# Layer 0's first projections row by row, chunk 1 ahead of the loop, adaptive modulation from iteration 0, w_out scaled on ScalarE

## The edit

Layer 0's start is reordered and three jobs are moved.

- The norm of duo 0 (iterations -4 and -3) is pulled into the stretch in which the ada tiles arrive: ScalarE's square at tile 8, its Ln and Exp at tile 14, TensorE's sum at tile 12, GpSimd's part right behind the issue of w_in.
- Every row block of w_in has a semaphore of its own in layer 0. `pe_begin` takes row block k, as soon as it is there, through all seven projections of chunk 0, in seven PSUM banks (`FIRST`). Then come the low rank part, the running sum, the transposes and three of the seven projections of chunk 1 (q and k of retention, both V parts), all ahead of iteration 0. The loop of TensorE starts at 0 in layer 0, and skips there what was done. Scores of chunk 0 wait for ScalarE to have read the two gate banks.
- The modulation columns are used and loaded from iteration 0 (`mods`), one iteration later than before; they are finished in steps of four.
- ScalarE scales the five w_out tiles, at the end of the same iterations, in both layers; GpSimd does not any more.
- SyncE starts its w_out and x stream when row block 6 has landed, not the last; x of duos 4 to 7 wait for `v_h` 2 to 5 each.

The diff, cut to its core:

```diff
     def mods(l, t):
-        a = QN[l] + 3 * (t + 1)
-        return range(a, min(a + 3, QN[l + 1])) if t >= -1 else range(0)
+        a = QN[l] + 3 * t
+        return range(a, min(a + 3, QN[l + 1])) if t >= 0 else range(0)
...
-        e.wait_ge(d_win.sem, 128)
+        e.wait_ge(d_winr[KC - 2].sem, 16)
...
-                e.wait_ge(g_wo.sem, nn(5 * l + i - 1))
+                e.wait_ge(a_wo.sem, nn(5 * l + i - 1))
                 d_wst[i % 2].up(e.dma_start(out=wst[i % 2], in_=w_out[l][k * 128:(k + 1) * 128, :]), 16)
             if l == 0:
                 for i in range(4, 8):
+                    e.wait_ge(v_h.sem, i - 2)
                     sp_x(e, i)
         for i in range(8):
...
         for k in range(KC):
             pool_win(e, 0, k)
+        pool_iter(e, 0, -4)
+        pool_iter(e, 0, -3)
...
-        d_win.up(e.dma_start(out=Win[:, k, :], in_=wiv[:, k, :]), 16)
+        (d_winr[k] if l == 0 else d_win).up(e.dma_start(out=Win[:, k, :], in_=wiv[:, k, :]), 16)
...
-        if -1 <= t <= 1:
-            for i in ((0, 1), (2, 3), (4,))[t + 1]:
-                k = WSC[i]
-                sc = col(("pscale", l), k, 1) if k < 2 else col(("gng", l), k - 5, 1)
-                e.wait_ge(d_wst[i % 2].sem, 16 * ((3, 2)[i % 2] * l + i // 2 + 1))
-                g_wo.up(e.tensor_scalar(Wout[:, k, :], wst[i % 2], sc, None, ALU.mult))
...
             for jc in range(16):
+                if jc == 12:
+                    e.wait_ge(v_cst.sem, 1)
+                    pe_iter(e, l, -3)
                 e.wait_ge(v_lo.sem, jc + 1)
...
-            e.wait_ge(v_cst.sem, 1)
-            pe_iter(e, l, -4)
-            pe_iter(e, l, -3)
+            pe_begin(e)
         else:
             e.wait_ge(v_dn.sem, 32)
-        for t in range(-2, 18):
+        for t in range(0 if l == 0 else -2, 18):
             pe_iter(e, l, t)
+
+    def pe_begin(e):
+
+        e.wait_ge(v_h.sem, 1); e.wait_ge(a_ln.sem, 1)
+        for k in range(KC):
+            if k == 6:
+                e.wait_ge(g_sqs.sem, 2)
+                p_st.up(e.matmul(ps[7][:, 0:256], onesb, sqs, start=True, stop=True))
+            e.wait_ge(d_winr[k].sem, 16)
+            for c0, c1, bank, done in FIRST:
+                ins = e.matmul(ps[bank][:, 0:c1 - c0], hT[:, 0, k, 0:128], Win[:, k, c0:c1], start=(k == 0), stop=(k == KC - 1))
+                if k == KC - 1 and done is not None:
+                    done.up(ins)
+        e.wait_ge(a_ln.sem, 2)
+        pe_ga(e, 0, ps[7])
+        e.wait_ge(d_small.sem, 144); e.wait_ge(v_zero.sem, 1)
+        e.wait_ge(a_ga.sem, 1)
+        p_gl.up(e.matmul(ps[6][:, 256:448], gaT[:, 0:128], wa2b, start=True, stop=True))
+        e.wait_ge(v_rb.sem, 1)
+        pe_proj(e, 1, 256, 640, 5, p_qkr)
+        pe_cs(e, 0, ps[7], 0)
+        e.wait_ge(d_cbt.sem, 16)
+        pe_tr(e, 0)
+        e.wait_ge(a_v.sem, 1)
+        pe_proj(e, 1, 640, 1024, 2)
+        pe_proj(e, 1, 1792, 2176, 3, p_v)
+
+    def pe_ga(e, du, bank):
+        for k in range(KC):
+            j = k % 4
+            ins = e.matmul(bank[32 * j:32 * j + 32, 0:256], Win[:, k, 2176:2208], hT[:, du % 2, k, :], start=(k < 4), stop=(k >= 4))
+        p_ga.up(ins)
+
+    def pe_tr(e, n):
+        e.wait_ge(a_u.sem, n + 1); e.wait_ge(v_rot.sem, n + 1); e.wait_ge(v_qkg.sem, n + 1)
+        for q in range(8):
+            ins = e.transpose(T6[:, q, :], qkt[:, 2 * q:2 * q + 2, :], ident)
+        p_tr.up(ins)
...
+            if g == 0:
+                e.wait_ge(a_sgr.sem, 1); e.wait_ge(a_sgg.sem, 1)
...
-                pe_mod(e, MODPS(i - QN[l]), modring[i % 3], cact)
+                pe_mod(e, MODPS(i), modring[i % 3], cact)
...
-            pe_cs(e, n)
+            if g > 0:
+                pe_proj(e, c, 256, 640, 5, p_qkr)
+            pe_cs(e, n, ps[6], 192)
 
             e.wait_ge(a_sgr.sem, n); e.wait_ge(a_sgg.sem, n)
             if 13 <= t:
                 e.wait_ge(a_n2ln.sem, 8 * l + t - 12)
-            pe_proj(e, c, 640, 1024, 2)
-            pe_proj(e, c, 1792, 2176, 3, p_v)
+            if g > 0:
+                pe_proj(e, c, 640, 1024, 2)
+                pe_proj(e, c, 1792, 2176, 3, p_v)
 
...
+    FIRST = ((256, 640, 5, p_qkr), (640, 1024, 2, None), (1792, 2176, 3, p_v), (0, 256, 6, p_u), (1408, 1792, 4, p_qkg),
+             (1024, 1408, 0, p_gr), (2192, 2576, 1, p_gg))
...
+            if jc == 8:
+                act_iter(e, 0, -4)
+            if jc == 14:
+                e.wait_ge(v_cst.sem, 1)
+                act_iter(e, 0, -3)
...
+        if st_duo(t - 1) is not None and n != 0:
+            act_rstd(e, 8 * l + st_duo(t - 1))
         if in_c(t):
             e.wait_ge(p_cs.sem, n + 1); e.wait_ge(v_qkg.sem, n); e.wait_ge(g_R.sem, nn(n - 1))
-            e.activation(ebn[:, 0:192], ps[6][:, 192:384], AF.Exp, bias=lnscc, scale=1.0)
-            e.activation(ebn[:, 192:384], ps[6][:, 192:384], AF.Exp, scale=-1.0)
-            a_eb.up(e.activation(G[:, c % 2, 2:4], ps[6][:, 384:386], AF.Exp))
+            cs = ps[7][:, 0:194] if n == 0 else ps[6][:, 192:386]
+            e.activation(ebn[:, 0:192], cs[:, 0:192], AF.Exp, bias=lnscc, scale=1.0)
+            e.activation(ebn[:, 192:384], cs[:, 0:192], AF.Exp, scale=-1.0)
...
+            a_sgr.up(e.activation(sg[:, c % 2, 0:384], ps[0 if n == 0 else 2][:, 0:384], AF.Silu))
+        if g == -2:
+            act_rstd(e, 1)
+            e.wait_ge(d_tab.sem, 32)
...
+            a_ga.up(e.activation(gaT, ps[7 if g == -2 else 5][:, 0:256], AF.Identity, bias=gbi, scale=gsc))
...
+        if -1 <= t <= 1:
+            for i in ((0, 1), (2, 3), (4,))[t + 1]:
+                k = WSC[i]
+                sc = col(("pscale", l), k, 1) if k < 2 else col(("gng", l), k - 5, 1)
+                e.wait_ge(d_wst[i % 2].sem, 16 * ((3, 2)[i % 2] * l + i // 2 + 1))
+                a_wo.up(e.activation(Wout[:, k, :], wst[i % 2], AF.Identity, scale=sc))
+
+    def act_rstd(e, du):
+        e.wait_ge(p_st.sem, du + 1); e.wait_ge(a_rstd.sem, du)
+        if du == 1:
+            a_ln.up(e.activation(lnv, ps[7][:, 0:256], AF.Ln, bias=epsc, scale=1.0))
+        else:
+            a_ln.up(e.activation(lnv.rearrange("p (b t) -> p b t", b=2), S01, AF.Ln, bias=epsc, scale=1.0))
+        e.wait_ge(a_ln.sem, du + 1); e.wait_ge(g_n1.sem, du)
+        a_rstd.up(e.activation(rstd, lnv, AF.Exp, scale=-0.5))
...
-            dve_iter(e, l, -4)
+            e.wait_ge(a_trig.sem, 2)
...
-            if t == 1 and l == 0:
-                mod_finish(e, l, 16, 24, ps[7][:, 384:392])
+            if g in (1, 2):
+                e.wait_ge(p_mod.sem, 16 + 4 * t)
+                mod_finish(e, 0, 12 + 4 * t, 16 + 4 * t, ps[7][:, 380 + 4 * t:384 + 4 * t])
```

More of the change, by code:

```diff
@@ L310, in build @@
     modsum = RM.alloc(48 * 4, F32)
-    TB_ = Bump(nb0, nb0 + 8192)
+    TB_ = Bump(RC, RC + 8192)
     posf = TB_.alloc(16 * 4, F32)
@@ L324, in build @@
     d_xin = [Tally(nc, "d_xin_%d" % i) for i in range(8)]
+    d_winr = [Tally(nc, "d_winr_%d" % i) for i in range(KC)]
     d_win = Tally(nc, "d_win"); d_wout = Tally(nc, "d_wout"); d_small = Tally(nc, "d_small"); d_wst = [Tally(nc, "d_wst_%d" % i) for i in range(2)]
@@ L703, in pe_wo, with pe_cs @@
         p_wo.up(ins)
-    def pe_cs(e, n):
+    def pe_cs(e, n, bank, o):
         e.wait_ge(a_spb.sem, n + 1)
-        e.matmul(ps[6][:, 192:384], tri, spb[:, :, 0:48], start=True, stop=True)
+        e.matmul(bank[:, o:o + 192], tri, spb[:, :, 0:48], start=True, stop=True)
         for q in range(2):
-            ins = e.matmul(ps[6][:, 384 + q:385 + q], spb[:, 2 * q:2 * q + 2, :], one32, start=True, stop=True)
+            ins = e.matmul(bank[:, o + 192 + q:o + 193 + q], spb[:, 2 * q:2 * q + 2, :], one32, start=True, stop=True)
         p_cs.up(ins)
@@ L827, in pe_iter @@
         if in_c(t):
-            e.wait_ge(a_u.sem, n + 1); e.wait_ge(v_rot.sem, n + 1); e.wait_ge(v_qkg.sem, n + 1)
-            for q in range(8):
-                ins = e.transpose(T6[:, q, :], qkt[:, 2 * q:2 * q + 2, :], ident)
-            p_tr.up(ins)
+            pe_tr(e, n)
             e.wait_ge(a_v.sem, n + 1)
@@ L837, in pe_iter @@
             if t == -2:
-                e.wait_ge(d_win.sem, 128 * (l + 1))
+                e.wait_ge(d_win.sem, 128)
             e.wait_ge(v_h.sem, 8 * l + ga_duo(t) + 1)
@@ L841, in pe_iter @@
             e.wait_ge(v_rb.sem, nn(n + 1 if in_c(t) else 0))
-            for k in range(KC):
-                j = k % 4
-                ins = e.matmul(ps[5][32 * j:32 * j + 32, 0:256], Win[:, k, 2176:2208], hT[:, ga_duo(t) % 2, k, :], start=(k < 4), stop=(k >= 4))
-            p_ga.up(ins)
+            pe_ga(e, ga_duo(t), ps[5])
         if in_t(t):
@@ L1059, in act_iter @@
                 e.wait_ge(v_zero.sem, 1)
-            a_e1.up(e.activation(spb[:, :, 0:48], ps[6][:, 0:192].rearrange("p (h d) -> p h d", h=4), AF.Exp, scale=-1.0))
+            gl = ps[6][:, 256:448] if n == 0 else ps[6][:, 0:192]
```

(27 more changed lines are left out.)

20 lines of the change are left out of this document (7 added, 13 removed).

## The program it belongs to

```
mod = silu(c) @ W_ada + b_ada          -> shift1, scale1, gate1, shift2, scale2, gate2
h = RMSNorm(x) * (1 + scale1) + shift1
proj = h @ w_in                        2576 columns: pooling input, retention q k v gate, GLA q k v a gate
A: causal pooling over windows 2/4/8/16, B: retention in chunks of 128, C: gated linear attention in chunks
x = x + gate1 * (concat(A * pool_scale, B, C * gla_norm_g) @ w_out)
h = RMSNorm(x) * (1 + scale2) + shift2
u = conv3(h @ w_up);  x = x + gate2 * ((silu(g) * a) @ w_down)
```

## Baseline

| | us |
|---|---|
| median of 3 runs | 1612.91 |
| range of the 3 runs | 1612.03 to 1614.49 |
| profiled execution, its own time | 1613.86 |
| its span, slowest core (core 7) | 1612.7 |
| fastest core of that execution | 1597.0 |
| TensorE busy | 1485.2 (92%) |
| VectorE busy | 1031.5 (64%) |
| GpSimd busy | 792.8 (49%) |
| ScalarE busy | 765.7 (47%) |

### Profiler output for the unedited kernel

The page is one execution under the profiler, slowest core; times in us unless marked ns, Lnnn a source line. Parts: engine busy times, 40 slices in busy tenths (PEclk is TensorE's granted clock), DMA queues, the critical chain, the costliest instruction groups (busy, mean ns, idle before and its releaser), DMA issues.

```text
span 1612.7 us, 29096 instructions; the slowest of 8 cores (1597.0 to 1612.7 us)
## 1 busy us (share of the span) xinstructions
PE 1485.2 (92%) x10144; PEld 864.7 (54%) x10144; DVE 1031.5 (64%) x1451; ACT 765.7 (47%) x1201; POOL 792.8 (49%) x628
## 2 busy tenths in 40 slices
PE   1187999999999999999997899999999999999998
PEld 0155777774444444444445677777544444444457
DVE  5354667767777427999225577766777732888745
ACT  3354555664666314566214555656445430455432
POOL 2475554465777444776537544447344441344301
PEclk9998999999999999999999999999999999999999
DMA  9965320007676546675492000002544352644262
GB/s 272 177 164 142 55 46 15 2 14 159 151 151 153 110 102 129 142 149 131 91 157 74 13 2 2 2 2 41 88 79 78 68 90 39 113 78 79 43 171 113
DMA packets 40269, 148.62 MB, mean 92 GB/s; under 512 B 5440, under 2 KB 5824, under 8 KB 38208
## 3 DMA queue, kind: packets, MB, share of 16 engines
q0 software_dynamic: 26304, 90.31, 33.3%
q1 hardware_dynamic: 13392, 54.10, 10.4%
q10 hardware_dynamic: 432, 2.36, 0.4%
HBM read 228.65 MB, written 8.39 MB: 147 GB/s over the span
## 4 chain that ended last, share of the span: by engine, by line
PE 72%; DVE 12%; DMA 5%; issue 4%; POOL 3%; ACT 3%; SPq 0%; DVEq 0%; ACTq 0%; POOLq 0%
PE ps L897 28%; PE ps L692 16%; PE ps L917 11%; PE ps L701 6%; DVE arena L1418 3%; PE ps L976 3%; DMA arena<-ada_w 3%; DVE arena L1421 3%; DVE arena L1420 2%; DMA arena<-w_down 1%; PE ps L830 1%; DMA arena<-ada_t 1%; PE ps L687 1%; PE ps L709 1%; PE ps L850 1%
## 5 line engine op out<-in xcount | busy, mean ns | idle before, releaser
L897 PE MATMUL ps<-arena 128*128 128x512 bf16 x2784 | 604.4, 379 | 3.8 <-DVE arena L1421 3.8
L897 PEld LDWEIGHTS ps<-arena 128*128 128x128 bf16 x2784 | 271.0, 98 | 336.1 <-issue 12.4
L610 POOL TENSOR_TENSOR arena<-arena 128x1024 bf16<-128x1024 f32 x88 | 207.9, 2363 | 277.1 <-ACT arena L1179 277.1
L692 PE MATMUL ps<-arena 128*128 128x384 bf16 (+1 forms) x1792 | 303.7, 322 | 0.7 <-issue 0.7
L1418 DVE SCALAR_TENSOR_TENSOR arena<-ps,arena 128x1023 f32<-128x1023 f32 x176 | 225.0, 1279 | 94.2 <-ACT arena L1171 94.1
L1171 ACT ACTIVATE arena<-ps,arena 128x1024 f32<-128x1024 f32 x176 | 212.7, 1209 | 144.4 <-PE ps L897 143.6
L1421 DVE SCALAR_TENSOR_TENSOR arena<-ps,arena 128x1022 f32<-128x1022 f32 x176 | 224.9, 1278 | 9.6 <-DVE arena L1418 0.5
L692 PEld LDWEIGHTS ps<-arena 128*128 128x128 bf16 x1792 | 173.1, 100 | 90.1 <-issue 5.7
L917 PE MATMUL ps<-arena 128*128 128x512 bf16 x924 | 202.7, 381 | 5.1 <-DMA arena<-w_down 4.5
L1437 DVE SCALAR_TENSOR_TENSOR arena<-ps,arena 128x512 f32<-128x512 f32 (+2 forms) x80 | 50.7, 643 | 217.8 <-PE ps L917 157.3
L917 PEld LDWEIGHTS ps<-arena 128*128 128x128 bf16 x924 | 90.6, 98 | 113.8 <-issue 8.0
(11 more groups left out here) (177 smaller groups left out, 1895.4 us busy)
## 6 DMA issues: line engine op xcount, KB each, us to landing
arena<-w_up POOLq DMA_DIRECT2D x88, 512.0 KB, 5.6
arena<-ada_t SPq DMA_DIRECT2D x48, 512.0 KB, 4.5
arena<-w_down POOLq DMA_DIRECT2D x32, 704.0 KB, 8.5
arena<-w_in POOLq DMA_DIRECT2D x16, 644.0 KB, 18.0
arena<-ada_w SPq DMA_DIRECT2D x16, 512.0 KB, 15.9
arena<-ada_w POOLq DMA_DIRECT2D x32, 256.0 KB, 5.6
outT<-arena SPq DMA_DIRECT2D x7, 1024.0 KB, 4.0
arena<-xT SPq DMA_DIRECT2D x6, 1024.0 KB, 13.5
```

What stands on the lines that cost most here:

```text
L610: g_act.up(e.tensor_tensor(actb[:, j, :], Y[:, j % 2, 0, :], Y[:, j % 2, 1, :], ALU.mult))
L692: ins = e.matmul(ps[bank][:, 0:c1 - c0], hT[:, c // 2 % 2, k, 128 * (c % 2):128 * (c % 2) + 128], Win[:, k, c0:c1], start=(k == 0), stop=( ...
L897: ins = e.matmul(pair(u)[:, 512 * tb:512 * tb + 512], wu[:, J % 3, k, 128 * q:128 * q + 128], src[:, k, :], start=(k == 0), stop=(k == KC ...
```

## Forecast, written ahead of the run

TensorE was taken to bound the kernel, so only its waits could be won. Terms -5.4 - 0.5 + 0.8 - 10.5 + 0.4 - 3.8 = -19.0, from the median 1612.9, gave 1594 us; range 1586 to 1603 for 8 in 10.

## Timing with the edit

New time over old: 0.9897, so faster.

The median fell from 1612.98 to 1596.64 us, a ratio of 0.9897 with an interval of 0.9885 to 0.9909: 16.3 us less. The forecast was 1594, so sign and range held, but several terms of its sum were sized wrongly: the start gained more than forecast and the later stages less. (In some executions one die of the chip runs slower at a lower granted clock; the ratios leave these out.)

A forecast was written before the change was run, and what follows sets the result against it.

The forecast's parts named there:

- Start: Layer 0 up to iteration 0, whose start was to move from 96.6 to 91.2 us: -5.4, ends -12.6 and -0.8.
- The clock at the start: TensorE at layer 0's start: low clock through block 7, whose matmuls take 2.2 us, as it waits between blocks.
- Iteration 0: Layer 0: VectorE's h 1.4 us faster, low clock around the transposes costing 0.9; term -0.5, ends -2 and +2.
- Iteration 1: Layer 0: ScalarE's two w_out scalings delay softplus and running sum, +0.8; a late modulation tile could add up to 4.
- Iteration 2, layer 0: Modulation wait goes, 2.7 us of w_out wait and 1.0 of low clock stay: 30.7 to 20.2, term -10.5.
- More modulation: Eleven iterations behind iteration 0 carry modulation tiles, not ten; two tiles more on a bound TensorE: +0.4, 0 to 0.6.
- Layer 1: Iteration 2 from 23.6 to 19.4 us, -4.2; iterations 0 and 1 -0.5 and +0.9; term -3.8, ends -6 and +1.
- Rival 1: The start gives nothing, as blocks are taken in one burst or block 7 lands 5 us late: 1599.5, chance 0.14.
- Rival 2: Layer 0, tiles of iterations 1 and 2: the modulation wait only halves, 8 of 17.4 us stay: 1602, chance 0.12.
- Rival 3: Low clock from block 7 through iteration 0, V projections 5.4 us, 0.7 more at each w_out wait: 1598, chance 0.07.
- Rival 4: ScalarE's in-order stream, held by late w_out tiles, delays softplus and running sum in both layers: +31, 1625, chance 0.04.
- Rival 5: The whole gain is on cores that don't set the end of the kernel: 1612, chance 0.03.

The follow-up runs named there:

- a_burst: The changed kernel with TensorE waiting for all eight w_in row blocks, then taking them in one burst: 1607.16 us, ratio 0.9943 against the kernel before.
- a_place2: As a_placed, but w_out tiles 3 and 4 scaled later in iteration 0, in ScalarE's waits behind its Silu table load: 1585.10 us, ratio 0.9815 against the kernel before.
- a_placed: The changed kernel with ScalarE's w_out scalings moved earlier, tiles 3 and 4 ahead of iteration 0's head norm: 1596.36 and 1597.69 us, ratio 0.9887 against the kernel before.

## Review

### Why the prediction was right or wrong, step by step

- **Start, forecast -5.4, measured -10.4.** The mechanism held: h ended at 61.1 (58.05 + 3.03; forecast 59.3, but the delay cost nothing), the norm of duo 1 was ready, TensorE had caught up by block 7. Two terms of the sum were mis-sized. The first is the delay of block 7, put at 2.0: the distance from block 6 was 4.0 us with the early stream and 3.9 without, so next to nothing. The Trainium skill, "DMA: Bandwidth & Descriptors", section "Issuing engines are not separate DMA queues", says that DMAs of all issuing engines run on the same 16 DMA engines and interleave. The forecast saw this in the slow first block; a price of it on the last block is shown by no run here. The second is the path behind block 7, which took 11.9 us on core 3 (72.1 to 84.0), not 15.2: the block 1.2 and not 2.2, q and k of chunk 1 1.3 and not 2.7, both at the full clock; the decay input 1.4 and not 1.6, the running sum 0.9 and not 1.3, nothing of the 0.7 for hand-overs. Against these the V projections of chunk 1 took 4.3 and not 3.9, since the clock fell at 80.0. The last 1.9 of the landing (74.0 forecast, 72.1 on this core) is the spread of the cores: on core 7 block 7's packets ended at 75.9 and iteration 0 began at 88.1.
- **The clock at the start.** TensorE did start at the low level, as forecast: up to 66.3 us a matmul of 384 columns took 524 ns, from there on 326. But the forecast kept it there through block 7, since TensorE waits between blocks. Here 42 matmuls ran from 61.45 to 70.5 in one piece, because blocks 0 to 5 lay ready or landed while it worked; afterwards it kept the full clock although it was idle for 0.54 us ahead of block 7. It lost it at 80.0, behind the wait of 2.38 us for ScalarE ahead of the transposes, in the V projections (columns as in the earlier trace rows):

```profile
66.30:80.00 13.70, 9.89 (x74) 6.21 (x73) 4.51 (x5) 5.00 (x11) 7.74 (x7) 1.00 1.06 212
80.00:83.40 3.40, 3.40 (x13) 1.66 (x11) 1.17 (x3) 3.36 (x7) 0.22 (x1) 0.50 0.99 295
```

  The Trainium skill, "TensorE: Matmul & The Clock Gate", section "HAM oscillation — how this bites in real kernels", advises to do all K tiles of a product before the next wait for a DMA. Done that way, in one burst behind the loads, iteration 0 starts 10.9 us later, as a_burst shows.
- **Iteration 0, forecast -0.5, measured -0.1.** VectorE's h took 2.66 us as forecast (against 4.05), and three cores take 14.3, the forecast 1.4 less than before. The low clock came as forecast on some cores: behind waits of 1.06, 1.66 and 1.00 the stretch of core 3 has a clock of 0.80 and lasts 17.1. Over the cores that is 1.3 above 14.3, where the forecast took 0.9. The hoist brought no more than 1.0.
- **Iteration 1, forecast +0.8, measured +2.0.** Two scalings of 1.13 stand ahead of the softplus, and TensorE's running sum waits for it 0.72 us: +1.3 on the cores with 15.7. The rest is the modulation tile that comes late on cores 0 and 2 (19.1 and 18.1), which the forecast named with "up to 4" and left out of the value.
- **Iteration 2, layer 0, forecast -10.5, measured -7.6.** The stage came to 21.1, not 20.2. Without the wait it is 16.8 (a_place2), not 16.5; a scaling took 1132 ns where I had used a copy of that shape, 1045, and the wait was 3.2, not 2.7. The low clock, put at 1.0, came to that as a mean, but of unlike cores: the stage takes 20.1 to 20.2 on four cores and 21.7 to 22.6 on the other four (hardware, below). The larger error is the subtrahend: 30.7 is the slowest core's stage; over the cores it was 28.7.
- **More modulation, forecast +0.4, measured +1.1** in iterations 3 to 15. The count was off: from iteration 0 on three tiles more are used and not two, one in iteration 9 and two in iteration 10, and these stages grew by 0.2 and 0.4 us. Another 0.3 lies in iteration 13, which uses no tile; its cause is open.
- **Layer 1, forecast -3.8, measured -1.9.** Iteration 2 -2.1 and not -4.2: it takes 16.2 without the wait (a_place2), then 3.2 of waiting and 1.7 of low clock on every core (21.1), and its old length was 23.2 as a mean where I had 23.6. Iterations 0 and 1 -0.6 and +0.8.
- **The sum.** By the table -16.9 without the FFN's scatter, against -19.0. A start 5.0 us better hid 7 us of terms that came out worse. That the total came out right is in part luck, and weaker evidence than it looks.
- **The rivals.** Rival 1 (start gives nothing) is what a_burst does, and not what the change does. Rival 2 stands in part: the tile is late in iteration 1 on two of eight cores, which is the sign of being wrong that the forecast named for iteration 1. Rival 3 was wrong for block 7, right in part for the V projections (4.3 us, not 5.4) and iteration 0, and right for its last clause, about 0.7 more at a w_out wait, in layer 1 on all cores and in layer 0 on four. Rival 4's mechanism is real, as a_placed showed, but the place that the change chose is late enough to avoid it. Rival 5 fell: the slowest core gained 16, the mean 15.5.

What stays open: whether GpSimd, with its scalings at other places of its own stream, would have done as well as ScalarE (no run tries it), whether the hoist gains or loses a few tenths, what decides whether a core loses the clock in a stop of 3.2 us, and why the x loads still delay a modulation tile on some cores and not on others.

### What to carry to other kernels

Moving a small operation to another engine gains only what its new place in that engine's stream allows: here the move gave next to nothing, and the right place for it 13 us, between a place that held up ScalarE's own next work (and in layer 0 had no tile yet) and one where its consumer already waited. A stop of TensorE of 3 us can cost half as much again in clock behind it, so a wait is worth removing whole. Accumulate by row as a large weight lands, and take a stage's old length from the mean of the cores, since the slowest core's own stages overstate what a change can win.
